# Interleaving attention heads and projection units in a two-block fp32 transformer kernel

### What does this kernel compute?

```python
h = rmsnorm_2(x, attn_norm_g[l])
proj = jnp.einsum('bsd,de->bse', h, w_in[l])              # 1024 -> 2304
qa, ka, va, qb, kb, vb = jnp.split(proj, split_pts, axis=-1)
qa, ka = rmsnorm_2(qa...), rmsnorm_2(ka...)               # 8 query heads, 2 key heads of 64
out_a = gqa_axial_attention(apply_axial_rope(qa), apply_axial_rope(ka), va)
lam = exp(sum(lq1 * lk1)) - exp(sum(lq2 * lk2)) + lambda_init
qb, kb = rmsnorm_2(qb...), rmsnorm_2(kb...)               # 4 heads, 2 components of 64
ob = differential_attention(qb, kb, vb, lam, rel_bias)    # (p0 - lam * p1) @ v, s + bias inside
out_b = rmsnorm_2(ob, b_subln_g[l]) * (1.0 - lambda_init)
x = x + jnp.einsum('bse,ed->bsd', concat([out_a, out_b]), w_out[l])
h = rmsnorm_2(x, mlp_norm_g[l])
x = x + jnp.einsum('bsf,fd->bsd', jnp.square(jax.nn.relu(h @ w_up[l])), w_down[l])
```

### What does the change do?

In the second block, the input projection's columns are taken in another order (keys and values of the first attention first), its units 11 to 17 stand between the heads of the first attention, and the first four units of the output projection between the differential heads. The transposes go in pairs; the norms' factors are applied in other places (the first attention's queries in its exponential); row maxima of the differential heads come from one operation with the bias added. Banks 0 to 3 go to the projections, 4 to 7 to the heads. VectorE's and ScalarE's programs follow. TensorE's new order:

The end of each expert and of the experts:

```diff
-                    down_(c, i0, nf - 1, fb, False, True)
+                    pe.wait_ge(sem(tag + "_hTl"), done + nf - 1 + 1 + fb)
+                    for n in range(2):
+                        for j in range(nd):
+                            pe.wait_ge(lo_done, c + j + 1 + ROUND * i0)
+                            last = down_step(c, i0, j, 0, n, False, j == nd - 1)
+                            if n == 1:
+                                last.then_inc(unit_used, 1)
+                        if n == 0:
+                            last.then_inc(sem("moe_y"), 1)
...
-                pe.wait_ge(sem("moe_yl"), e * 2 + 2)
-                for t in range(NT):
-                    for n in range(2):
+                for n in range(2):
+                    pe.wait_ge(sem("moe_yl"), e * 2 + n + 1)
+                    for t in range(NT):
...
-            pe.wait_ge(sem("moe_go"), 4 * NE + 4)
             passes = pe.value_load(order[0:1, 8:9], min_val=0, max_val=MORE)
             with pe.If(passes > 0):
+                pe.wait_ge(sem("moe_go"), 4 * NE + 4)
```

In the first attention, VectorE's splits of units come later among the heads' operations (ScalarE's to a smaller extent):

```diff
             r_sums()
+            k_sums(0)
             rotate_q(0, ebuf)
-            follow(KA, 1, 0)
-            k_sums(0)
             rotate_q(1, hbuf)
-            follow(QA0, 1, 0)
             k_scaled(0, (bank[5], bank[7]))
-            follow(QA0 + 1, 1, 0)
+            evac_turned(2, 0, bank[6], "qn")
             q_sums(0)
-            follow(VA, 1, 0)
-            evac_turned(2, 0, bank[6], "qn")
-            follow(KB, 1, 0)
...
             weigh(1)
-            follow(QB0, 1, 0)
+            follow(KA, 1, 0)
             k_scaled(1, bank[0:2])
             row_max(2)
             out_lo(0)
-            follow(QB0 + 1, 1, 0)
+            follow(QA0, 1, 0)
```

More of the change, by code:

```diff
@@ L830, in _, with pairs_turned, in2 @@
                     pe.wait_ge(sem("o_x"), v * 4 + 4)
[L832 to L835, removed]
+            turn_half("attn2", 0, 4)
+            def pairs_turned(o, src, at, n):
+                for m in range(n):
+                    for t in range(NT):
+                        last = nc.tensor.transpose(o[:, m * 256 + t * P:m * 256 + (t + 1) * P],
+                                                   src[:, t, at + m * P:at + (m + 1) * P], ident)
+                last.then_inc(sem("h2_T"), 1)
+            def in2(u):
+                n = u // 4
+                if u % 4 == 0 and n >= 2:
                     pe.wait_ge(sem("in2_c"), 2 * (n - 1))
@@ L838, in _ @@
                 if n < 4:
-                    chunk512(U_IN2 + 4 * n, 0, b, normed("attn2") if n == 0 else None)
+                    product(U_IN2 + u, 0, (2 * (u % 4), 2 * (u % 4) + 1), WIDE, b, 0, KD - 1)
                 else:
-                    for u in range(2):
-                        product(U_IN2 + 16 + u, 0, range(4 * u, 4 * u + 4), 256, b, 0, KD - 1)
-            pe.wait_ge(sem("in2_c"), 10)
[L845 to L929, removed]
-            out_proj(U_OUT2, "mlp2")
+                    product(U_IN2 + u, 0, range(4 * (u - 16), 4 * (u - 16) + 4), 256, b, 0, KD - 1)
@@ new lines, in scores_a, with turn_a @@
+            def scores_a(h):
+                if h >= 2:
+                    pe.wait_ge(sem("head_e"), 2 * NH + 2 * h - 2)
+                r0 = (h // 4) * 64
+                for qb in range(2):
+                    last = mm(bank[4 + h % 2][:, qb * 256:(qb + 1) * 256], hT2[r0:r0 + 64, h % 4, qb * P:(qb + 1) * P],
+                              hT2[r0:r0 + 64, 4, :], start=True, stop=True)
+                last.then_inc(sem("head_S"), 1)
+            def turn_a(h):
+                pe.wait_ge(sem("head_p"), NH + h + 1)
+                if h >= 1:
+                    pe.wait_ge(sem("head_pT"), NH + h)
+                for kb in range(2):
+                    for qb in range(2):
+                        last = nc.tensor.transpose(bank[6][:, kb * 256 + qb * P:kb * 256 + (qb + 1) * P],
+                                                   ebuf[:, h % 2, qb * 256 + kb * P:qb * 256 + (kb + 1) * P], ident)
+                last.then_inc(sem("head_PT"), 1)
@@ new lines, in values_a @@
+            def values_a(h):
+                pe.wait_ge(sem("head_pT"), NH + h + 1)
+                if h >= 2 and h % 2 == 0:
+                    pe.wait_ge(sem("head_ol"), NH + h // 2)
+                r0 = (h % 2) * 64
+                v0 = 640 + (h // 4) * 64
+                for kb in range(2):
+                    last = mm(bank[7][r0:r0 + 64, 0:256], act[:, kb, v0:v0 + 64],
+                              hbuf[:, h % 2, kb * 256:(kb + 1) * 256], start=(kb == 0), stop=(kb == 1))
+                last.then_inc(sem("head_O"), 1)
@@ new lines, in scores_b, with turn_b @@
+            def scores_b(h):
+                if h >= 1:
+                    pe.wait_ge(sem("b_nm"), h)
+                for c in range(2):
+                    for qb in range(2):
+                        last = mm(bank[4 + c][:, qb * 256:(qb + 1) * 256],
+                                  hT2[c * 64:c * 64 + 64, 5 + h, qb * P:(qb + 1) * P],
+                                  hT2[c * 64:c * 64 + 64, 9 + h, :], start=True, stop=True)
+                last.then_inc(sem("b_S"), 1)
+            def turn_b(h):
+                pe.wait_ge(sem("b_p"), h + 1)
+                if h >= 1:
+                    pe.wait_ge(sem("b_pT"), h)
+                for kb in range(2):
+                    for qb in range(2):
+                        last = nc.tensor.transpose(bank[6][:, kb * 256 + qb * P:kb * 256 + (qb + 1) * P],
+                                                   hbuf[:, 0, qb * 256 + kb * P:qb * 256 + (kb + 1) * P], ident)
+                last.then_inc(sem("b_PT"), 1)
@@ new lines, in values_b @@
+            def values_b(h):
+                pe.wait_ge(sem("b_pT"), h + 1)
+                if h >= 1:
+                    pe.wait_ge(sem("ob_c"), 2 * h)
+                for qb in range(2):
+                    for kb in range(2):
+                        last = mm(bank[7][:, qb * P:(qb + 1) * P], hbuf[:, 1, kb * 256 + qb * P:kb * 256 + (qb + 1) * P],
+                                  act[:, kb, 1792 + h * P:1792 + (h + 1) * P], start=(kb == 0), stop=(kb == 1))
+                last.then_inc(sem("b_O"), 1)
@@ new lines, in turn_ob, with out2 @@
+            def turn_ob(h, o):
+                pe.wait_ge(sem("ob_c"), 2 * h + 2)
+                for t in range(NT):
+                    last = nc.tensor.transpose(o[:, t * P:(t + 1) * P], xn[:, t, h * P:(h + 1) * P], ident)
+                last.then_inc(sem("ob_T"), 1)
+            def out2(u, ks=(0, 1)):
+                pair, n = WO_UNITS[u]
+                if pair < 2:
+                    pe.wait_ge(sem("head_ol"), NH + 2 * pair + 2)
+                else:
+                    pe.wait_ge(sem("ob_l"), 2 * pair - 2)
+                pe.wait_ge(lo_done, U_OUT2 + u + 1)
+                for k in ks:
+                    for t in range(NT):
+                        a = (hth, htl) if pair < 2 else (xth, xtl)
+                        h, l = (v[:, 2 * pair + k, t * P:(t + 1) * P] for v in a)
+                        last = mm3(bank[2 * n + t][:, :], h, l, (U_OUT2 + u) % SPLIT, slice(k * WIDE, (k + 1) * WIDE),
+                                   pair + k == 0, 2 * pair + k == KD - 1)
+                if 1 in ks:
+                    last.then_inc(unit_used, 1)
@@ L931, in _ @@
+            turn_b(2)
+            pe.wait_ge(sem("b_nm"), NB2)
+            turn_ob(0, bank[4])
+            values_b(2)
+            turn_ob(1, bank[5])
+            turn_b(3)
+            out2(4)
+            values_b(3)
+            pe.wait_ge(sem("b_pT"), NB2)
+            turn_ob(2, bank[6])
+            out2(6, (0,))
+            turn_ob(3, bank[4])
+            out2(5)
+            out2(6, (1,))
+            turn_half("mlp2", 0, 4)
+            out2(7)
             ffn("ff", U_FF2, FF2 // FM, 3, 1, FM, 4, 0, done=DONE_MOE, rows_ready=normed("mlp2"),
@@ L1047, in ffn @@
                     late[0]()
-                    followed(c, nd, i0, late[1])
+                    late[1](0)
+                    follow(c, nd - 1, i0)
+                    late[1](1)
+                    follow(c + nd - 1, 1, i0)
                 elif leave:
@@ L1316, in _ @@
                         A(oy[:, n * WIDE:(n + 1) * WIDE], bank[4 + n][:, :], ACT.Copy).then_inc(sem("o_y"), 1)
[L1319 to L1322 removed]
+                    sc.wait_ge(sem("o_x"), v * 4 + 4)
+            turned_hi("attn2", 0, 4)
+            squares("attn2", 0)
+            turned_hi("attn2", 1, 6)
+            squares("attn2", 1)
             sc.wait_ge(sem("rel_st"), 16 * NB2)
@@ new lines, in square_b, with evac_pairs @@
+            def square_b(a):
+                for t in range(NT):
+                    o = act[:, t, 2304:2816] if a else bsq[:, t, 0:512]
+                    A(o, act[:, t, 768 + a:1280 + a], ACT.Square).then_inc(sem("b_sq"), 1)
+            def evac_pairs(lot, g, n, o, gain=None):
+                sc.wait_ge(sem("h2_T"), lot)
```

(246 more changed lines are left out.)

348 lines of the change are left out of this document (121 added, 227 removed).

### What did one profiled run look like?

The page is one execution under the profiler, slowest core; times in us unless marked ns, Lnnn a source line. Parts: engine busy times, 40 slices in busy tenths (PEclk is TensorE's granted clock), DMA queues, the critical chain, the costliest instruction groups (busy, mean ns, idle before and its releaser), DMA issues.

```text
span 1376.4 us, 18780 instructions
## 1 busy us (share of the span) xinstructions
PE 1305.8 (95%) x6058; PEld 1067.2 (78%) x6058; DVE 1035.9 (75%) x1473; ACT 855.7 (62%) x1257; POOL 35.6 (3%) x48
## 2 busy tenths in 40 slices
PE   8999999997897999999999999999989885999998
PEld 6878888886675888888888888888877744888887
DVE  7486555568557999999999999999994755555554
ACT  6555444456444887878787878787865543544443
POOL 0000000001000000000000000000000301000000
PEclk9999999999898999999999999999999886999999
DMA  9644555554113889989797989898884400445540
GB/s 366 246 162 175 188 192 194 186 183 153 62 69 114 334 327 353 359 316 374 307 377 298 368 307 361 317 370 340 345 331 145 171 0 1 153 183 184 183 153 31
DMA packets 46585, 319.31 MB, mean 232 GB/s; under 512 B 5232, under 2 KB 6512, under 8 KB 8272
## 3 DMA queue, kind: packets, MB, share of 16 engines
q1 hardware_dynamic: 44704, 316.40, 61.0%
q10 hardware_dynamic: 1728, 2.10, 0.5%
q0 software_dynamic: 112, 0.26, 0.1%
HBM read 316.64 MB, written 2.10 MB: 232 GB/s over the span
## 4 chain that ended last, share of the span: by engine, by line
PE 86%; DVE 8%; issue 2%; ACT 2%; DMA 0%; DVEq 0%; POOL 0%; SPq 0%; ACTq 0%
PE bank L367 25%; PE bank L369 25%; PE bank L368 25%; PE bank L754 2%; DVE wl L1422 2%; PE bank L431 2%; DVE x L1944 1%; PE bank L860 1%; PE bank L403 1%; PE bank L617 1%; PE bank L616 1%; ACT wh L945 1%; PE bank L881 1%; PE bank L774 0%; PE bank L773 0%
## 5 line engine op out<-in xcount | busy, mean ns | idle before, releaser
L1422 DVE TENSOR_TENSOR wl<-raw,wh 128x1024 fp32r<-128x1024 f32 x598 | 714.1, 1220 | 209.5 <-ACT wh L945 199.3
L945 ACT ACTIVATE wh<-raw 128x1024 fp32r<-128x1024 f32 x598 | 630.7, 1059 | 319.5 <-PE bank L369 316.3
L367 PE MATMUL bank<-wh,xth 128*128 128x512 f32 (+2 forms) x1170 | 465.2, 398 | 5.4 <-DVE xtl L2138 1.8
L369 PE MATMUL bank<-wh,xtl 128*128 128x512 f32 (+2 forms) x1170 | 454.9, 389 | 0.0
L368 PE MATMUL bank<-wl,xth 128*128 128x512 f32 (+2 forms) x1170 | 454.7, 389 | 0.0
L367 PEld LDWEIGHTS bank<-wh,xth 128*128 128x128 f32 x1170 | 221.7, 189 | 50.4 <-DVE xtl L2138 2.2
L369 PEld LDWEIGHTS bank<-wh,xtl 128*128 128x128 f32 x1170 | 221.3, 189 | 46.4
L368 PEld LDWEIGHTS bank<-wl,xth 128*128 128x128 f32 x1170 | 222.1, 190 | 42.1
L367 PE MATMUL bank<-wh,hth 128*128 128x512 f32 x456 | 178.6, 392 | 0.0
L369 PE MATMUL bank<-wh,htl 128*128 128x512 f32 x456 | 177.9, 390 | 0.0
L368 PE MATMUL bank<-wl,hth 128*128 128x512 f32 x456 | 177.4, 389 | 0.0
(11 more groups left out here) (296 smaller groups left out, 784.6 us busy)
## 6 DMA issues: line engine op xcount, KB each, us to landing
raw<-weights_dram SPq DMA_DIRECT2D x299, 1024.0 KB, 4.9
x<-x_dram SPq DMA_DIRECT2D x2, 512.0 KB, 6.9
wide<-bias_scratch ACTq DMA_DIRECT2D x8, 128.0 KB, 2.4
out_dram<-x SPq DMA_DIRECT2D x4, 256.0 KB, 2.1
fixed<-fixed_dram SPq DMA_DIRECT2D x1, 536.0 KB, 11.0
bias_scratch<-act ACTq DMA_DIRECT2D x2, 256.0 KB, 8.6
bias_scratch<-hbuf ACTq DMA_DIRECT2D x2, 256.0 KB, 14.9
rows<-rows_dram POOLq DMA_DIRECT2D x1, 256.0 KB, 4.4
```

The costliest lines, as they stand in the source:

```text
L367: mm(o, lh, wh[:, wi, sl], start=start, stop=False)
L369: return mm(o, ll, wh[:, wi, sl], start=False, stop=stop)
L945: A(wh[:, c % SPLIT, 0:n], raw[:, (c // 2) % RAW, (c % 2) * UNIT:(c % 2) * UNIT + n], ACT.Copy).then_inc(hi_done, 1)
L1422: V.tensor_tensor(wl[:, c % SPLIT, 0:n], raw[:, (c // 2) % RAW, (c % 2) * UNIT:(c % 2) * UNIT + n], f32(wh[:, c % SPLIT, 0:n]), ALU.subtra ...
```

### What were the times without the change?

| | before |
|---|---|
| median of 3 runs | 1376.84 us (1376.34 to 1380.29) |
| the profiled execution | 1378.57 us |
| its span | 1376.4 us |
| TensorE (PE) busy | 1305.8 us, 95% |
| VectorE (DVE) busy | 1035.9 us, 75% |
| ScalarE (ACT) busy | 855.7 us, 62% |
| DMA, mean | 232 GB/s |
| chain that ended last, TensorE's share | 86% |

### What did the forecast say?

The prediction took TensorE to be bound by other engines around the second block's attention, and summed 28 + 3 + 2 = 33 us off 1376.84 us to 1344 us, range 1328 to 1361.

### What happened to the run time?

The edit saved 1.5% of the run time.

The changed kernel takes 1357.15 us (median of 4 runs, 1354.38 to 1357.31), the kernel before 1376.78 us beside it: a ratio of 0.9847, 95% interval 0.9827 to 0.9868, or 19.6 us less. The forecast was 1344 us, range 1328 to 1361. The gain is 1.5% of the time: clear of the spread of the runs, but under the 2% from which a change is called faster here, an outcome (same) to which the prediction gave 0.05.

The account below looks back on a forecast made before the run.

Parts of the forecast that it names:

- I expect two thirds back, 28 us: Second block's attention: projection units put between heads let softmax run under a unit, returning 28 us of some 43 us.
- The ceiling of some 43 us: Around the second block's attention, TensorE's 25.0 us idle plus about 18 us lost to lower clock: the most that can return.
- the third of the loss that it left for this and all other waits: Second block's attention: waits that remain, for value products' copies, rotation, and VectorE's row maxima, mixing and weight split in differential heads.
- reordering should return 2 us, since its splits come later: First attention: values wait 3.9 us on ScalarE's copies of the weights; the new order was to return 2 us.
- 3 us: Experts' end, TensorE idle 8.2 us in 40: scatter by halves and the branch's load ahead of the wait return 3 us.
- The way to the other side: Late heads delay later weight splits; twelve woven heads waiting 3.6 us each, 1 us lost per expert: 1385 us; slower 0.07.

### Why the direction was right and two terms of the sum were not

The kernel became 19.6 us faster (1376.78 to 1357.15 us), where 33 us were forecast: 28 from weaving projection units between the second block's heads, 3 from the experts' end, 2 from the first attention. The time lies in the range of 1328 to 1361 us, but most of the gain did not come from where it was expected. **The main cause of the measured outcome is VectorE's order in the first attention**: with that order alone the kernel before took 11.5 us less (1365.06 us), and the changed kernel without it, every engine's first attention as before, took 12.8 us more (1369.93 us). That second time also is 6.6 us less than the kernel before, which is what the woven second block and the experts' end gave together. The experts' end alone gave 2.4 us, so about 4 us are left for the weaving. That the range was met is partly luck: two errors of opposite sign met, and with the first attention left as it was the time, 1369.93 us, lay outside it.

- **Step "I expect two thirds back, 28 us", of some 43 us that TensorE loses around the second block's attention to waiting and to a lower clock: this failed.** The ceiling of some 43 us, 25.0 idle and about 18 in clock, was read rightly from TensorE's rows, but here that idle time was not time that other work could fill. In the changed kernel 20.5 of the 25.0 us of idle time are still there, and TensorE's busy time in the stretch fell by only 2.6 us (129.6 to 127.0) as the mean granted clock went from 0.85 to 0.89. Three things kept the gain small:
  - The eight heads of the first kind hold TensorE themselves. Transposes, scores and values take 0.44 + 1.06 + 1.01 = 2.5 us a head at full clock, and one unit makes a step of 5.45 us without a gap. Putting their units back in one piece cost only 4.0 us (6.7 in the trace). The Trainium skill, page "FP8 and Floating Point Precision", section "TensorE Precision Notes", states that true fp32 needs four passes through the array; the trace agrees roughly: a 256-column fp32 score product took 0.53 us (1.06 for two), 256 columns of the rounded products 0.11 (0.23 for 512), 4.7 times as much.
  - In the differential heads the units do run under the waits, but their weight splits came with them into VectorE's order between exponentials and mixing, 2.2 us a head with ScalarE's half. The prediction named a weight split in each step; the third of the loss that it left for this and all other waits was far too little. Moving VectorE's part behind the next head's row maxima took 6.8 us off the changed kernel (1350.33 us); putting the units behind the heads added 4.3 us, not the 10.9 us that they take.
  - New chains stand where the order changed: 10.5 us from the ninth unit of the projection to the first scores, 3.9 of them idle, for squares, sums and rotation; and 3.8 us of waiting for the scaled keys of the differential heads. Weight splits stand in both chains too: one of 1.06 us on ScalarE ahead of the squares, and one of 1.06 us on ScalarE and 1.23 on VectorE ahead of the scaled keys. Undoing each of the two weavings cost about 4 us, together more than the 4 us that are left for the woven block as a whole; that these chains use up the difference is argued from the traces, and no run shows it by itself.
- **Step "reordering should return 2 us, since its splits come later", in the first attention: the direction held, the term was mis-sized; it measured 11.5 us.** The price was read from one wait of TensorE, 3.9 us at the values for ScalarE's copies, and with VectorE's order alone that wait did fall by 2 us, to 1.9. The same table had 6.3 us more ahead of the first scores, all on VectorE (3.7, 1.6 and 1.0), where five weight splits, 5.2 us together, stood in VectorE's chain; after the change 1.9 us are left there. The stretch from the first transposes of its heads to the experts' first gather held 18.7 us of idle time at a mean granted clock of 0.87. In the profile 8.7 us of idle time went, and TensorE's busy time for the same work fell by another 5.5 us as its clock rose to 0.94. The prediction, which counted the clock around the second block, left it out here.
- **Step "3 us" for the experts' end: held, 2.4 us (1.0 to 5.0).** The wait ahead of the first transposes fell from 5.9 to 3.1 us. The experts' loop was 1.3 us longer in the profile, some of what the end gained.
- **The way to the other side**, 1385 us because a late head delays every later split, happened in part and the other way round: the split delayed the head. It cost part of the gain and not all of it.

The Trainium skill, page "Perfetto Trace Analysis", section "Optimization Strategy", says that where the most contended engine changes over time, interleaving the regimes may improve performance. Here the two weavings that were undone one at a time were worth 4.0 and 4.3 us, so the runs agree in sign, though their intervals overlap that of the changed kernel. That section's next advice, to find what blocks each gap, is what gave the larger numbers, 11.5 and 6.8 us.

### What carries over to other kernels?

Before pricing an interleaving by the idle time of the busiest engine, lay out one step of the small work: what it needs of that engine itself, and how long its chain through the others is. When units of dense work move between such steps, their preparation on the in-order engines moves too; put it where the chain waits anyway, after the operation that the next step needs. Read the chain of waits for foreign work in it: moving five splits of up to 1.2 us from ahead of the first scores, and later ones among the heads, took 11.5 us off, more than the woven second block and the experts' end together (6.6 us).

### What did the runs show of the hardware?

In these traces short gaps and a lower clock came together. In the first attention the granted clock rose from 0.87 to 0.94 as idle time fell from 18.7 to 10.0 us, and TensorE's busy time for the same work fell by 5.5 us beyond the gaps. In the differential heads of the changed kernel, 8.4 us idle in 35.9, it was still 0.83. After TensorE had waited 3.5 us for the experts' sum and 1.4 us more behind the transposes, the projection's first products followed one another every 0.43 us at the lower of TensorE's two levels (1.2 GHz, granted clock 0.50 from 1022 to 1026 us of the changed kernel's span); once it had worked on, every 0.23 us at the upper (2.4 GHz, 1.00 from 1027.6 us). Executions of the same instructions differ too: with the changed second block TensorE was busy 127.0 us in one trace and 130.3 us in another, at a mean granted clock of 0.89 and 0.88.
